# Two float32r parts in place of three bf16 parts around a mixture of experts, paired rows in the down weights, and eight cache copies issued at other places

## The chip, the cores and the metric

The kernel runs on one core of one Trainium2 chip. The metric is the device time of one execution in microseconds (us). A measurement of this kernel is the median of several runs; the three runs of the kernel before the change spread over 0.24%.

## The reference, cut to what matters

One inference step of a small decoder: 256 prompt tokens and 32 sample tokens (288 rows of 1024 features) go through an even layer (recurrent branch and windowed attention), a mixture of experts, an odd layer (three dilated attentions) and a second mixture of experts. The part that the change touches is this:

```python
scores = jax.nn.sigmoid(xf @ w_router)                    # 288 x 64
top_e  = group_limited_top_8(scores + router_bias)        # 8 of 64 experts per token
gate   = scores[top_e] / sum(scores[top_e]) * 2.5
def expert_block(xb, e):
    hb = jax.nn.silu(xb @ w_gate[e]) * (xb @ w_up[e])     # 1024 -> 256
    return hb @ w_down[e]                                 # 256 -> 1024
routed = segment_sum(expert_outputs * gate)               # back to the tokens
out    = routed + (silu(xf @ ws_gate) * (xf @ ws_up)) @ ws_down
```

All inputs and outputs are float32, and 64 experts of 3 MB each are read in both layers. The step also returns the key and value caches of the sample sequences, shifted by four rows: most of each cache is copied from one place in HBM to another.

## The kernel before, in words

**Order of the work.** Even layer, LayerNorm, routing and shared expert (`moe_route_pe`, `moe_shared_pe`, L1186 to L1261), experts (`moe_pairs_*`, L1441 to L1755), odd layer (`od_stage_*`, `od_dec_*`), then routing, shared expert and experts of the second layer. Every engine has its own program; they meet by semaphores.

**The expert loop.** An iteration handles four experts as two pairs, q = 0 and q = 1; there are 16 iterations per layer. A pair fills the 128 rows of the array with two experts of at most 64 tokens each. On TensorE (PE) one iteration consists of:

- `gather_pe` (L1494): the tokens of four experts are picked out of the 288 by a product with a one-hot matrix `pm` (128 tokens by 192 slots). To keep float32 exactly, the tokens stand in `xb` as three bf16 parts. A chunk of 128 features takes 7 products (3 parts of two full token tiles and one tile that holds the 3 parts of the 32 samples); 8 chunks make 56 products of 192 columns (L1503), once per iteration.
- `turn_pe` (L1512): the one-hot matrix turned round, with the gates (L1520).
- `down_pe` (L1548) and `up_pe` (L1524): the expert weights in float32 (L1558, L1536).
- `hidden_pe` (L1540): two transposes (L1544).
- `scatter_pe` (L1562): expert outputs are added to the tokens by a product with `pgt`. The outputs stand in `yb` as three bf16 parts, so a pair takes 12 products of 512 columns for the 256 prompt tokens (L1574) and 12 products of 256 columns for the samples (L1567).

ScalarE (ACT) and VectorE (DVE) make the parts of the outputs in four steps in `parts` (L1656) and `outputs` (L1720): ACT rounds, DVE subtracts, ACT rounds, DVE subtracts. GpSimd (POOL) builds `pm` for the next iteration in `slots_of` (L1461 to L1486): L1476 fills two bf16 halves, L1482 adds them. Each layer has 31 scatters of this kind and a last one in float32 (`scatter_last_pe`, L1576), and 16 gathers: 15 full iterations, a gather ahead of them and a step behind them.

**Ahead of the loop.** The parts of the tokens are made by ACT (`first_part` L388, L1418, L1419, L1427), DVE (`moe_rest_dve` L1435) and POOL (`moe_rest_pool` L1444), beside the routing on DVE (L1271 to L1302, then L1328 to L1363), which PE waits for at L1210. ACT's first part waits for the stores of the even layer's states (L387).

**Loads.** SyncE (SP) issues nearly all transfers in one program order, and each of them starts when those ahead of it are under way. A ring of four slots holds four experts. `expert` (L2361) issues gate and up weights (L2371) when the slot's `up_pe` is done and the down weights (L2378) when `down_pe` is done. A row of gate or up weights that goes to one partition is 8 KB of consecutive HBM; the down weights are two separate rows of 4 KB (L2358). `shift` (L2339) issues the cache copies (L2344): a copy of kind 3 is 4.1 MB, one of kind 2 is 2.1 MB. Four of kind 3 go out between the first expert loads of the first layer, two at L2452 and two at L2459, and four of kind 2 between those of the second layer, at L2526.

Of the kernel before, what the change touches and what calls it, by code (L numbers as in the profile page):

```python
# [20 lines left out]
BF16 = mybir.dt.bfloat16  # L21
ALU = mybir.AluOpType
# [140 lines left out]
def build(nc, a, o):  # L163

    ctx = ExitStack()
    with ctx:
# [13 lines left out]
        xT = sb("xT", [P, NC, NTP])  # L180
        mixT = sb("mixT", [P, 8, NT])
# [15 lines left out]

        arena = sb("arena", [P, 16900])

        def cut(sizes, base=0):  # L200
            views, at = {}, base
            for name, shape in sizes:
# [4 lines left out]
                elif len(shape) == 3:  # L207
# [17 lines left out]
        MO, _ = cut([("x_rest2", (D,)), ("ln", (D,)), ("yb", (3, D // 2)), ("y_rest", (D,)),  # L225
                     ("xb", (8, D // 2)), ("own_gate", (2,)), ("gsum", (18,)), ("h", (DE,)), ("hT", (2, P)),
                     ("sg", (DE,)), ("pgt", (2, NT // 2)), ("pm", (3, REGION // 2)), ("cur", (3, 4)), ("slots", (CAP,)), ("pad", (20,)), ("grest", (3, NE)), ("gparts", (9, NE // 2)),
                     ("wr", (NC, NE)), ("lgt", (NTP,)), ("rb", (NE,)), ("scores", (3, NE)), ("biased", (3, NE)), ("top", (24, 8)),
                     ("gs", (3, 8)), ("gt", (3, 64)), ("eq", (3, 64)), ("rank", (3, 8)), ("t8", (3, 8)),
                     ("rep", (3, NE)), ("sel", (3, NE)), ("gate", (3, NE)), ("pos", (3, NE)), ("cnt", (16,)), ("counts", (66,)),  # L230
                     ("own", (NE,)), ("lead", (NE,)), ("ends", (NE,)), ("lead_sel", (3, NE)), ("rows", (NE // 2,)), ("tab", (CAP,)),
                     ("eo", (2, 3, REGION // 2)), ("xg", (NC, REGION))])

        MO["shg"], MO["sh"] = (MO["yb"].rearrange("p k n -> p (k n)")[:, k * 2 * NT:(k + 1) * 2 * NT].rearrange(
# [10 lines left out]
        f_samp, ln_scratch = MO["y_rest"], MO["ln"]  # L245
        xb = MO["xb"].rearrange("p k n -> p (k n)").bitcast(BF16).rearrange("p (k n) -> p k n", k=8)
        x_rest = [mixT[:, :, :].rearrange("p j t -> p (j t)")[:, t * D:(t + 1) * D] for t in range(2)] + [MO["x_rest2"]]
        yb = MO["yb"].rearrange("p k n -> p (k n)").bitcast(BF16).rearrange("p (k n) -> p k n", k=3)
        pgt = MO["pgt"].rearrange("p q n -> p (q n)").bitcast(BF16).rearrange("p (q n) -> p q n", q=2)
        pm = MO["pm"].rearrange("p t n -> p (t n)").bitcast(BF16).rearrange("p (t n) -> p t n", t=3)  # L250
# [913 lines left out]
        PM_STEPS, PM_DONE, FIRST = 12, 10, 0  # L1164
# [13 lines left out]
        s_plast = sem("s_plast")  # L1178
        pgt_last = MO["wr"].rearrange("p c e -> p (c e)")[:, 0:NT]
# [24 lines left out]
        def moe_pos_pe(pe, L):  # L1204

            pe.wait_ge(s_sel, 3 * L + 1)
# [11 lines left out]
        def moe_shared_pe(pe, L):  # L1218
# [4 lines left out]
            for j in range(2):  # L1223
                for c in range(NC):
                    ins = pe.matmul(ps[:, 4 + j, 0:NT], wg[:, c, j * P:(j + 1) * P], xT[:, c, 0:NT], start=c == 0,
# [4 lines left out]
                for c in range(NC):  # L1230
                    if j == 1 and c == 4:
                        moe_pos_pe(pe, L)
                    ins = pe.matmul(ps[:, 6 + j, 0:NT], wu[:, c, j * P:(j + 1) * P], xT[:, c, 0:NT], start=c == 0,
# [90 lines left out]
        def moe_pos_dve(v, L):  # L1324
# [1397 lines left out]
```

## Time and profile before

| | us |
|---|---|
| median of 3 runs | 1598.1 |
| lowest and highest run | 1594.96 and 1598.79 |
| span of the profiled execution, first to last instruction | 1589.5 |
| TensorE busy | 1529.5 (96%) |
| VectorE, ScalarE, GpSimd busy | 507.4, 420.3, 288.9 |
| moved by DMA | 540.70 MB, mean 340 GB/s |

The profiled execution has a span and no run time of its own; it lies 8.6 us below the median. A busy engine is one with an instruction in flight, so 96% says that PE is hardly ever empty, and not that it works at its best. The first expert loop lies at 192 to 715 us, the odd layer at 724 to 998 us, the second loop at 1050 to 1573 us.

### The profile page before, as it was taken

What the parts mean: (1) busy time and instruction counts of PE and PEld (TensorE: products, weight loads), DVE (VectorE), ACT (ScalarE), POOL (GpSimd) and SP (SyncE); (2) the same over time, 40 slices, a digit from 0 to 9 for tenths busy, and PEclk for the clock granted to TensorE, in tenths of its full rate; (3) what the DMA queues carried; (4) which work ended last, traced back from release to release, by engine and by line L of the source; (5) the groups of instructions that cost most, each with busy time, mean ns of one, the idle gap of its engine ahead of it and who ended that gap; (6) DMA issues with size and microseconds to landing.
All of it is one profiled execution on the core that took longest, in us unless ns stands there. A gap on an engine that the chain in (4) does not pass through costs nothing.

```text
span 1589.5 us, 26348 instructions
## 1 busy us (share of the span) xinstructions
PE 1529.5 (96%) x9766; PEld 817.1 (51%) x9828; DVE 507.4 (32%) x1345; ACT 420.3 (26%) x848; POOL 288.9 (18%) x623
## 2 busy tenths in 40 slices
PE   9898999999999999999999899999999999999996
PEld 7564544544445444447578776645444454444442
DVE  2636622222222222223023333742223222222224
ACT  1254222222222222222022332512222222222223
POOL 0000323222232223100000300132223222232200
PEclk9999999999999999999999999999999999999998
DMA  9998999999999999975288486999999999999991
GB/s 313 339 333 306 369 399 390 388 377 370 384 386 389 374 367 388 388 300 203 89 323 302 178 301 226 403 366 418 383 368 388 387 389 375 367 388 384 391 373 44
DMA packets 107040, 540.70 MB, mean 340 GB/s; under 512 B 10805, under 2 KB 14773, under 8 KB 72820
## 3 DMA queue, kind: packets, MB, share of 16 engines
q1 hardware_dynamic: 105264, 536.76, 86.8%
q0 software_dynamic: 1664, 3.26, 0.6%
q8 instruction: 30, 0.49, 0.1%
q14 instruction: 14, 0.11, 0.0%
q10 hardware_dynamic: 68, 0.08, 0.0%
HBM read 535.63 MB, written 59.58 MB: 374 GB/s over the span
## 4 chain that ended last, share of the span: by engine, by line
PE 89%; DVE 6%; issue 2%; ACT 2%; DMA 1%; POOL 0%; DVEq 0%; ACTq 0%
PE ps L1536 28%; PE ps L1558 14%; PE ps L1574 10%; PE ps L1503 9%; PE ps L1887 6%; PE ps L548 3%; PE ps L1846 3%; PE ps L2141 2%; PE ps L1567 2%; PE ps L1520 1%; PE ps L2041 1%; PE ps L1544 1%; PE ps L2157 1%; PE ps L2200 1%; PE ps L2222 1%
## 5 line engine op out<-in xcount | busy, mean ns | idle before, releaser
L1536 PE MATMUL ps<-ring,arena 128*64 128x512 f32 x2048 | 450.4, 592 | 0.0
L1536 PEld LDWEIGHTS ps<-ring,arena 128*64 128x64 f32 x2048 | 147.1, 137 | 291.4 <-issue 291.4
L1558 PE MATMUL ps<-ring,arena 128*64 128x512 f32 x1024 | 233.8, 598 | 1.3 <-ACT arena L1653 1.3
L1574 PE MATMUL ps<-arena 128*128 128x512 bf16 x682 | 162.2, 379 | 9.9 <-issue 9.9
L1476 POOL TENSOR_SCALAR arena<-arena 128x64 bf16<-128x64 f32 x360 | 168.3, 493 | 6.0 <-POOLq L1472 6.0
L1482 POOL TENSOR_TENSOR arena<-arena 128x576 bf16<-128x576 bf16 x30 | 38.3, 1277 | 682.3 <-PE ps L1520 682.3
L1503 PE MATMUL ps<-arena 128*128 128x192 bf16 (+1 forms) x1792 | 159.3, 246 | 1.9 <-issue 1.1
L1503 PEld LDWEIGHTS ps<-arena 128*128 128x128 bf16 (+1 forms) x1792 | 150.2, 98 | 11.1 <-issue 3.6
L1660 ACT ACTIVATE arena<-ps 128x512 bf16<-128x512 f32 x124 | 74.0, 597 | 221.3 <-PE ps L1558 221.3
L1725 DVE TENSOR_TENSOR arena<-ps,arena 128x512 f32<-128x512 f32 x124 | 85.8, 692 | 146.3 <-ACT arena L1660 146.3
L1737 DVE SCALAR_TENSOR_TENSOR arena<-arena,ps 128x256 f32<-128x256 f32 x64 | 30.7, 480 | 304.4 <-ACT arena L1669 304.4
L1705 DVE CAST arena<-ps 128x256 bf16<-128x256 f32 x64 | 27.2, 425 | 313.0 <-PE ps L1520 313.0
L1558 PEld LDWEIGHTS ps<-ring,arena 128*64 128x64 f32 x1024 | 67.9, 136 | 113.3 <-issue 109.8
L1647 ACT ACTIVATE arena<-ps 128x384 f32<-128x384 f32 x128 | 62.9, 491 | 212.8 <-PE ps L1503 212.8
L1574 PEld LDWEIGHTS ps<-arena 128*128 128x128 bf16 x744 | 67.7, 98 | 79.6 <-issue 13.1
L1669 ACT ACTIVATE arena<-ps 128x256 f32<-128x256 f32 x64 | 24.5, 383 | 315.8 <-PE ps L1536 315.8
L1887 PE MATMUL ps<-xT,ring 128*128 128x288 f32 x384 | 96.1, 407 | 0.9 <-PE ps L1895 0.5
L1730 DVE TENSOR_TENSOR arena<-arena 128x512 bf16<-128x512 f32 x124 | 87.3, 706 | 4.8
L1887 PEld LDWEIGHTS ps<-xT,ring 128*128 128x128 f32 x384 | 71.9, 190 | 21.1 <-issue 1.3
L1665 ACT ACTIVATE arena<-arena 128x512 bf16<-128x512 f32 x124 | 77.6, 626 | 14.9 <-DVE arena L1725 14.9
L548 PE MATMUL ps<-xT,ring 128*128 128x288 f32 x224 | 60.0, 420 | 0.0
L548 PEld LDWEIGHTS ps<-xT,ring 128*128 128x128 f32 x224 | 42.4, 195 | 10.6
(350 smaller groups left out, 1308.8 us busy)
## 6 DMA issues: line engine op xcount, KB each, us to landing
ring<-in_w_exp_gate SPq DMA_DIRECT2D x128, 1024.0 KB, 8.7
ring<-in_w_exp_up SPq DMA_DIRECT2D x128, 1024.0 KB, 10.8
ring<-in_w_exp_down SPq DMA_DIRECT2D x128, 1024.0 KB, 7.7
out_dil_kv_sample<-in_cache_dil_kv SPq DMA_DIRECT2D x8, 4080.0 KB, 33.5
ring<-in_w_in_odd SPq DMA_DIRECT2D x6, 3072.0 KB, 13.9
out_dil_kv_sample<-in_cache_dil_kv SPq DMA_DIRECT2D x8, 2032.0 KB, 22.0
ring<-in_cache_dil_kv SPq DMA_DIRECT2D x4, 2048.0 KB, 9.6
ring<-in_cache_dil_kv SPq DMA_DIRECT2D x32, 256.0 KB, 9.0
```

Source lines behind the costliest of these rows:

```text
L548: ins = pe.matmul(ps[:, 4 + k % 2, 0:NT], w[:, c, k * P - 768 * m:(k + 1) * P - 768 * m], xT[:, c, 0:NT], start=c == 0, stop=c == NC - 1)
L1476: ins = pool.tensor_scalar(eo[:, k, t, WINDOWS[e]:WINDOWS[e] + CAP], slots, cur[:, t, e:e + 1], None, ALU.is_equal)
L1503: ins = pe.matmul(ps[:, TOK_A + k % 2, (c % 2) * REGION:(c % 2 + 1) * REGION], xb[0:m, tile, c * P:(c + 1) * P], pm[0:m, tile // 3, :], st ...
L1536: ins = pe.matmul(ps[64 * u:64 * u + CAP, WORK, :], MO["xg"][:, c, WINDOWS[2 * q + u]:WINDOWS[2 * q + u] + CAP], w[:, c], start=c == 0, st ...
L1558: ins = pe.matmul(ps[64 * u:64 * u + CAP, TOK_A + hf, :], MO["hT"][:, j, 64 * u:64 * u + CAP], w[:, j, hf * BANK:(hf + 1) * BANK], start=j ...
L1574: pe.matmul(ps[:, 2 * t + hf, :], pgt[:, q, t * P:(t + 1) * P], yb[:, part, hf * BANK:(hf + 1) * BANK], start=False, stop=False)
L1647: act.activation(MO["xg"][:, 2 * k:2 * k + 2, :], ps[:, TOK_A + k % 2, 0:2 * REGION].rearrange("p (c s) -> p c s", c=2), ACT.Copy).then_in ...
L1660: act.activation(yb[:, 0, hf * BANK:(hf + 1) * BANK], ps[:, TOK_A + hf, :], ACT.Copy).then_inc(s_yb[L], 1)
L1665: act.activation(yb[:, 1, half], MO["y_rest"][:, half], ACT.Copy).then_inc(s_yb[L], 1)
L1725: v.tensor_tensor(MO["y_rest"][:, half], ps[:, TOK_A + hf, :], yb[:, 0, half], ALU.subtract).then_inc(s_yc[L], 1)
L1730: v.tensor_tensor(yb[:, 2, half], MO["y_rest"][:, half], yb[:, 1, half], ALU.subtract).then_inc(s_yc[L], 1)
L1887: ins = pe.matmul(ps[:, bank, 0:NT], w[:, c, b_ * P:(b_ + 1) * P], xT[:, c, 0:NT], start=c == 0, stop=c == NC - 1)
```

## The change

Three things change.

1. **Parts.** Tokens (`xp`) and expert outputs (`yy`) stand as two float32r parts, the one-hot matrices `pm` and `pgt` are float32r. A gather takes 5 products a chunk in place of 7 (40 in place of 56 an iteration), a scatter 8 of 512 columns in place of 12. The samples are scattered in float32 from `y` itself: 4 products of 256 columns in place of 12 in bf16. The outputs' parts take three steps: ACT copies `y` out of PSUM, ACT rounds, DVE subtracts. The tokens' parts take two: ACT rounds (L388), DVE subtracts; ACT's seven later copies and POOL's three subtractions go. `turn_pe` keeps a bf16 copy `pmb` of `pm`, made by one more POOL addition per iteration and, for the first gather, by one more DVE copy. The copy `pgt_last` goes.
2. **Down weights.** A partition gets two neighbouring rows, 8 KB in one piece. For this `hidden_pe` and `moe_shared_pe` take every second column.
3. **Copies.** The four copies of kind 3 (samples 4 to 7) are issued behind the loads of the first four weight slots of the odd layer, ahead of the load of `c_prompt`; the four of kind 2 behind the odd layer's cache loads of samples 0 to 3, ahead of the waits and loads of its decode part.

```diff
-            act.activation(xb[rows, part_at(t, 0)], x_tok[rows, t, :], ACT.Copy).then_inc(s_xb, 1)
+            act.activation(xp[rows, 2 * t, :], x_tok[rows, t, :], ACT.Copy).then_inc(s_xb, 1)
...
-                    ins = pe.matmul(ps[:, 4 + j, 0:NT], wg[:, c, j * P:(j + 1) * P], xT[:, c, 0:NT], start=c == 0,
+                    ins = pe.matmul(ps[:, 4 + j, 0:NT], wg[:, c, j:DE:2], xT[:, c, 0:NT], start=c == 0,
...
-            for part in range(1, 3):
-                v.tensor_copy(pos[NSA * part:NSA * (part + 1), 2, :], pos[0:NSA, 2, :]).then_inc(s_rt[L], 1)
-                ch.n += 1
-            v.wait_ge(s_rt[L], ch.n)
+            ch(v.tensor_copy(pos[NSA:2 * NSA, 2, :], pos[0:NSA, 2, :]))
...
             ch(ins)
+            v.sem_inc(s_sel, 1)
+            ch(v.tensor_copy(pmb, full(pm[:, :, :])))
             v.sem_inc(s_sel, 1)
...
         def moe_rest_dve(v, L):
 
             for t in range(3):
-                rows = slice(0, ROWS[t])
-                v.wait_ge(s_xb, 10 * L + t + 1)
-                v.tensor_tensor(x_rest[t][rows], x_tok[rows, t, :], xb[rows, part_at(t, 0)],
-                                ALU.subtract).then_inc(s_rest, 1)
-
-        def moe_rest_pool(pool, L):
...
+                m = ROWS[t]
+                lo = xp[0:P, 2 * t + 1, :] if t < 2 else xp[NSA:2 * NSA, 4, :]
+                v.wait_ge(s_xb, 3 * L + t + 1)
+                v.tensor_tensor(lo, x_tok[0:m, t, :], full(xp[0:m, 2 * t, :]), ALU.subtract).then_inc(s_rest, 1)
...
+            pool.memset(full(xp[2 * NSA:P, 4, :]), 0.0).then_inc(s_xz, 1)
...
-                pool.tensor_tensor(pm, eo[:, 0], eo[:, 1], ALU.add).then_inc(s_pm[L], 1)
-                pool.wait_ge(s_pm[L], PM_STEPS * i + 10)
+                pool.tensor_tensor(pm[:, :, :], eo[:, 0], eo[:, 1], ALU.add).then_inc(s_pm[L], 1)
+                pool.tensor_tensor(pmb, eo[:, 0], eo[:, 1], ALU.add).then_inc(s_pm[L], 1)
+                pool.wait_ge(s_pm[L], PM_STEPS * i + 11)
...
-                for tile in range(7):
-                    m = 3 * NSA if tile == 6 else P
+                for tile in range(5):
                     ins = pe.matmul(ps[:, TOK_A + k % 2, (c % 2) * REGION:(c % 2 + 1) * REGION],
-                                    xb[0:m, tile, c * P:(c + 1) * P], pm[0:m, tile // 3, :],
-                                    start=tile == 0, stop=tile == 6)
+                                    xp[:, tile, c * P:(c + 1) * P], pm[:, tile // 2, :],
+                                    start=tile == 0, stop=tile == 4)
...
-                ins = pe.transpose(ps[:, WORK, j * P:(j + 1) * P], MO["h"][:, j * P:(j + 1) * P], ident)
+                ins = pe.transpose(ps[:, WORK, j * P:(j + 1) * P], MO["h"][:, j:DE:2], ident)
...
-            pe.wait_ge(s_yc[L], 4 * n + 4)
-            for part in range(3):
-                for d in range(4):
-                    pe.matmul(ps[32 * d:32 * d + 32, ACC_SAMPLES, 0:256], pgt[:, q, 2 * P:NT],
-                              yb[:, part, 256 * d:256 * d + 256], start=False, stop=False)
+            pe.wait_ge(s_yb[L], 4 * n + 2)
+            for d in range(4):
+                pe.matmul(ps[32 * d:32 * d + 32, ACC_SAMPLES, 0:256], full(pgt[:, q, 2 * P:NT]),
+                          MO["y"][:, 256 * d:256 * d + 256], start=False, stop=False)
+            pe.wait_ge(s_yc[L], 2 * n + 2)
             for t in range(2):
                 if t and between:
                     between()
-                for part in range(3):
+                for part in range(2):
                     for hf in range(2):
                         pe.matmul(ps[:, 2 * t + hf, :], pgt[:, q, t * P:(t + 1) * P],
-                                  yb[:, part, hf * BANK:(hf + 1) * BANK], start=False, stop=False)
+                                  yy[:, part, hf * BANK:(hf + 1) * BANK], start=False, stop=False)
...
+            pe.wait_ge(s_xb, 3 * (L + 1))
+            pe.wait_ge(s_rest, 3 * (L + 1))
+            pe.wait_ge(s_xz, L + 1)
...
-                    v.tensor_tensor(yb[:, 2, half], MO["y_rest"][:, half], yb[:, 1, half],
+                    v.tensor_tensor(yy[:, 1, half], MO["y"][:, half], full(yy[:, 0, half]),
                                     ALU.subtract).then_inc(s_yc[L], 1)
...
-                        (ring[:, slot, 4096:6144].rearrange("p (j n) -> p j n", j=2), wd.rearrange("(j p) n -> p j n", p=P))]
+                        (ring[:, slot, 4096:6144].rearrange("p (j n) -> p j n", j=2), wd.rearrange("(p j) n -> p j n", j=2))]
...
             expert(0, 0, 0, True)
-            shift(3, (4, 5))
...
             gain_bias(1, a["ln2_g"][0], a["ln2_b"][0])
-            shift(3, (6, 7))
             expert(0, 0, 3, True)
...
                 load(1, m, in_cols(a["w_in_odd"][0], m, 6 * 768))
+            shift(3, range(4, NB))
             sp.wait_ge(s_ln, LN_ALL * 2)
             sp.dma_start(gbf[:, 0:9 * P], a["c_prompt"]).then_inc(s_dp, 16)
...
                 elif b == 2:
                     shift(2, (2, 3))
+            shift(2, range(4, NB))
             sp.wait_ge(s_ot, 2 + 8)
             sp.wait_ge(s_kst[1], 16 * 12)
...
             gain_bias(3, a["ln2_g"][1], a["ln2_b"][1])
-            shift(2, range(4, NB))
             expert(1, 0, 3, True)
```

## Rows read from the trace of the kernel before

**Rows 1.** The page: the chain that ended last, by engine.
```profile
PE 89%; DVE 6%; issue 2%; ACT 2%; DMA 1%; POOL 0%; DVEq 0%; ACTq 0%
```

**Rows 2.** The chain, part of one iteration: start, us, what.
```profile
608.02 0.44 PE ps L1567 x12
...
608.62 2.54 PE ps L1574 x11
611.16 2.33 PE ps L1503 x28
...
619.99 6.87 PE ps L1536 x32
```

**Rows 3.** Windows of one iteration: us, busy (x) of five engines, PEclk, DMA, GB/s.
```profile
205.03:238.04 33.01, 32.69 (x216) 15.05 (x216) 8.57 (x22) 8.07 (x16) 8.11 (x19) 1.00 1.01 410
...
568.20:601.20 33.00, 32.68 (x216) 14.99 (x216) 8.52 (x22) 8.06 (x16) 8.14 (x18) 1.00 0.95 381
```

**Rows 4.** Waits of the SP queue: us in total, times, longest.
```profile
SPq L2378 <- PE ps L1558: 437.9, 60, 9.8
```

**Rows 5.** DMA of one iteration (602 to 635 us), then of 610 to 618 us.
```profile
DMA packets 2241, 12.59 MB, mean 381 GB/s; under 512 B 192, under 2 KB 192, under 8 KB 1216
...
DMA packets 493, 3.36 MB, mean 420 GB/s; under 512 B 48, under 2 KB 48, under 8 KB 118
```

**Rows 6.** Float32 products on the chain outside the loop: start, us, what.
```profile
179.23 0.57 PE ps L1251 x8
...
729.92 0.61 PE ps L334 x8
...
809.52 7.76 PE ps L1887 x32
...
899.69 2.82 PE ps L2041 x24
```

**Rows 7.** Shapes of two of those lines: instructions, busy us, mean ns, idle before.
```profile
L334 PEld LDWEIGHTS ps<-square,x_tok 32*128 32x128 f32 x32 | 2.3, 136 | 2.0 <-issue 1.5 <-DVE x_tok L465 0.3 <-DVE xT L343 0.2
...
L2041 PE MATMUL ps<-arena 128*128 128x64 f32 x144 | 17.7, 277 | 0.0
```

**Rows 8.** Timeline of DVE and POOL in one iteration.
```profile
621.28 1.47 DVE L1730 TENSOR_TENSOR arena<-arena 128x512 bf16<-128x512 f32 x2
...
630.68 1.28 POOL L1482 TENSOR_TENSOR arena<-arena 128x576 bf16<-128x576 bf16 x1 [23.59 <-PE ps L1520]
```

**Rows 9.** Timeline ahead of the loops: a store's waiter, routing beside POOL, PE's wait.
```profile
144.14 1.06 ACT L388 ACTIVATE arena<-x_tok 128x1024 bf16<-128x1024 f32 x1 [1.86 <-DMA out_lru_conv_sample<-arena]
...
1020.77 2.21 DVE L1285 TENSOR_TENSOR arena<-arena 128x192 f32<-128x192 f32 x1
...
1025.22 0.36 DVE L1287 TENSOR_TENSOR arena<-arena,misc 128x192 f32<-128x192 f32 x1
...
1022.73 2.23 POOL L1444 TENSOR_TENSOR arena<-arena 32x1024 f32<-32x1024 f32 x1
...
1030.22 0.88 PE L1210 MATMUL ps<-arena,square 128*128 128x64 f32 x6 [0.94 <-DVEq L1303]
```

**Rows 10.** Timeline of SP in the odd layer: issues.
```profile
700.24 15.81 SPq L2337 DMA_DIRECT2D ring<-in_w_in_odd  x4
729.10 0.37 SPq L2468 DMA_DIRECT2D gb<-in_c_prompt  x1
754.77 45.24 SPq L2337 DMA_DIRECT2D ring<-in_w_in_odd  x2
...
896.18 1.65 SPq L2337 DMA_DIRECT2D ring<-in_cache_dil_kv  x3
921.25 1.77 SPq L2495 DMA_DIRECT2D arena<-in_cache_dil_kv  x4
```

**Rows 11.** PE in the odd layer: first prompt scores (chain), fifth block of keys (timeline).
```profile
803.92 0.87 PE ps L2018 x12
...
928.53 2.06 PE L2141 MATMUL ps<-square,arena 128*128 128x128 f32 x16
```

More of the change, by code:

```diff
@@ L21 @@
 BF16 = mybir.dt.bfloat16
+F32R = mybir.dt.float32r
 ALU = mybir.AluOpType
@@ L180, in build @@
         xT = sb("xT", [P, NC, NTP])
+        mix_at = -(-nc.sbuf_base // 32) * 32
         mixT = sb("mixT", [P, 8, NT])
@@ L195, in build @@
         row_head = misc[:, MISC - NH:MISC]
+        arena_at = -(-nc.sbuf_base // 32) * 32
         arena = sb("arena", [P, 16900])
@@ L224, in build @@
         OD["k"] = OD["qk"][:, 1].rearrange("p g (i t) -> p g i t", t=NT)
[L225 to L232, printed above, removed]
@@ L234, in build @@
-        MO["shg"], MO["sh"] = (MO["yb"].rearrange("p k n -> p (k n)")[:, k * 2 * NT:(k + 1) * 2 * NT].rearrange(
+        XP_AT, PM_AT, PGT_AT, WR_AT = 2 * D, 7 * D, 7 * D + 3 * REGION, 10496
+        MO, _ = cut([("ln", (D,)), ("y", (D,)), ("xp", (5, D)), ("pm", (3, REGION)), ("pgt", (2, NT)),
+                     ("eo", (2, 3, REGION // 2)), ("h", (DE,)), ("hT", (2, P)), ("sg", (DE,)), ("own_gate", (2,)),
+                     ("pmb", (3, REGION // 2)), ("gsum", (18,)), ("cur", (3, 4)), ("slots", (CAP,)), ("pad", (20,))])
@@ new lines, in build @@
+        late, _ = cut([("wr", (NC, NE)), ("lgt", (NTP,)), ("rb", (NE,)), ("scores", (3, NE)), ("biased", (3, NE)),
+                       ("top", (24, 8)), ("grest", (3, NE)), ("gparts", (9, NE // 2)),
+                       ("gs", (3, 8)), ("gt", (3, 64)), ("eq", (3, 64)), ("rank", (3, 8)), ("t8", (3, 8)),
+                       ("rep", (3, NE)), ("sel", (3, NE)), ("gate", (3, NE)), ("pos", (3, NE)), ("cnt", (16,)),
+                       ("counts", (66,)), ("own", (NE,)), ("lead", (NE,)), ("ends", (NE,)), ("lead_sel", (3, NE)),
+                       ("rows", (NE // 2,)), ("tab", (CAP,)), ("xg", (NC, REGION))], WR_AT)
@@ new lines, in build, with rounded @@
+        MO.update(late)
+        def rounded(name, shape, at):
+            return nc.alloc_sbuf_tensor_at(name, [P] + shape, F32R, offset=at)
+        xp = rounded("xp", [5, D], arena_at + 4 * XP_AT)
+        pm = rounded("pm", [3, REGION], arena_at + 4 * PM_AT)
+        pgt = rounded("pgt", [2, NT], arena_at + 4 * PGT_AT)
+        yy = rounded("yy", [2, D], mix_at)
+        full = lambda ap: ap.bitcast(F32)
+        MO["shg"], MO["sh"] = (mixT[:, :, :].rearrange("p j t -> p (j t)")[:, k * 2 * NT:(k + 1) * 2 * NT].rearrange(
@@ L244, in build @@
         gparts = MO["gparts"].rearrange("p k n -> p (k n)").bitcast(BF16).rearrange("p (t k n) -> p t k n", t=3, k=3)
[L245 to L250, printed above, removed]
+        pmb = MO["pmb"].rearrange("p t n -> p (t n)").bitcast(BF16).rearrange("p (t n) -> p t n", t=3)
+        f_samp, ln_scratch = MO["y"], MO["ln"]
         eo_flat = MO["eo"].rearrange("p k t n -> p (k t n)")
@@ L1397, in moe_shared_dve @@
                 v.tensor_tensor(MO["sh"][:, j, :], MO["shg"][:, j, :], ps[:, 6 + j, 0:NT], ALU.mult).then_inc(s_sh, 1)
-        def part_at(t, part):
-            return 3 * t + part if t < 2 else 6 + part
         def moe_act_head(act, L):
@@ L1413, in moe_act_head @@
                            ACT.Sigmoid).then_inc(s_sc, 1)
-            for t in range(3):
-                rows = slice(0, ROWS[t])
-                act.wait_ge(s_rest, 6 * L + t + 1)
-                act.activation(xb[rows, part_at(t, 1)], x_rest[t][rows], ACT.Copy).then_inc(s_xb, 1)
-            act.activation(xb[NSA:2 * NSA, 6], x_rest[2][0:NSA], ACT.Copy).then_inc(s_xb, 1)
             for j in range(2):
@@ L1519, in turn_pe @@
                     first = WINDOWS[2 * q + u]
-                    ins = pe.matmul(ps[CAP * u:CAP * u + CAP, turn_bank(q), at:at + w], pm[0:m, t, first:first + CAP],
+                    ins = pe.matmul(ps[CAP * u:CAP * u + CAP, turn_bank(q), at:at + w], pmb[0:m, t, first:first + CAP],
                                     turn_b[0:m, q, t, P - m:P + 6], start=True, stop=True)
@@ L1749, in last @@
             def last(n, q, it):
-                v.tensor_copy(pgt_last, pgt[:, q, :]).then_inc(s_plast, 1)
+                pass
             over_pairs(v, L, first, step, last)
```

56 lines of the change are left out of this document (19 added, 37 removed).

## The prediction

> **What bounds it now.** I read the chain by engine first: PE holds 89% of it [rows 1]. The chain inside an expert iteration is unbroken PE work, from samples and scatter through gather to down and up [rows 2], and the windows of single iterations all last 33.0 us at full granted clock, with 32.7 us of PE busy [rows 3]; the 30 full iterations of both layers repeat this to 0.01 us. So 30 x 33.01 = 990 of 1589.5 us are a PE-bound loop. SP's own waits come next: its down loads alone wait 437.9 us for PE [rows 4], so the transfers wait for PE and not the other way. But DMA is close behind: an iteration moves 12.59 MB, which at the 420 GB/s of a stretch of pure 8 KB rows takes 30.0 us [rows 5], and at the 410 GB/s of the first full iteration, where DMA had a backlog, 30.7 us [rows 3]. PE can get about 2.5 us an iteration faster before DMA sets the period. Weights are issued about half an iteration ahead of use, so DMA may be late by some us without a stall; what counts is its work per iteration.
>
> I make the sum against the profiled span, 1589.5 us; the median, 1598.1, lies 8.6 us above it, and I add that at the end. Under 0.3% (some 5 us) nothing can be told from no change here.
>
> **Scatter.** 12 products of 512 columns take 2.54 us (one record is missing), 0.212 us each [rows 2]. No row shows a float32r product. From below it could cost as much as the bf16 one, from above as much as a float32 one, which is two instructions of 242 ns at 288 columns each [rows 6], four times as many passes. I take one pass, by the row that is nearest, the bf16 scatter of the same shape: parts that are rounded beforehand leave nothing that a second pass could add. Four products fewer save 0.85 us a pair, 1.70 an iteration. The samples become 4 float32 products in 8 instructions; the same shape takes 0.57 us at the shared expert [rows 6] against 0.44 now [rows 2]: +0.13 a pair, +0.26 an iteration (bounds 0 and +0.4).
>
> **Gather.** 56 products of 192 columns, two stretches like the one shown, take 4.66 us, 83 ns each [rows 2], just their columns. The 40 new ones stream 80 ns each too, but their 128-column weight loads are four bytes wide. Float32 products with 64 columns, where the load must be the limit, come every 118 ns (24 in 2.82 us) [rows 6, 7]; that is two weight loads per product, high and low. Transposes, with one load of 128 float32 columns each, come every 76 ns (8 in 0.61 us) [rows 6, 7]. A float32r product has one load, so the transposes are nearer, and the load hides behind the 80 ns. I take 83 ns: 3.33 us, -1.33 an iteration. The ends are 83 and 118 ns with one pass (-1.33, +0.06), and 320 with four.
>
> **Period.** PE: 33.01 - 1.70 + 0.26 - 1.33 = 30.24 us. DMA: 30.0 to 30.7, nearer the first, since down rows of 8 KB make all packets like those of the 420 GB/s stretch. I take 30.4 us; 30 x 2.61 = 78.3 us. The two scatters outside full iterations give 2 x 0.72 = 1.4 and the two first gathers 2.7.
>
> **What else moves in the loop, at nothing.** The outputs' parts now end after three steps in place of four; the old chain ended at 622.75 us and PE scatters at 626.9, behind 6.87 us of `up_pe` [rows 2, 8], so the new wait on DVE has a cover of some 4 us; without it the chain would cost what it overruns. POOL adds one addition of 1.28 us to an iteration in which it waited 23.6 us [rows 8]; behind it stand `gates_of` and, through it, `turn_pe`, at 12 us' distance. Transposing and loading every second column may double a weight load: from 0 to +0.2 us a pair, +14 us in all; I take 0, as no row shows a stride and loads run ahead of the products.
>
> **Ahead of the loops.** POOL's three subtractions go. Beside them two successive DVE steps of routing took 2.2 us each, of which the first stands there, where one of the same size took 0.36; the one shown ended 0.25 us after POOL's turn from one subtraction to the next [rows 9], so I read it as waiting for POOL. That is some 3.7 us less on DVE in each layer, of which PE can use only the 0.94 us that it waits for routing [rows 9]. In the first layer ACT's first part waited 1.86 us for a store that sat behind cache copies [rows 9]; without them it should land earlier. The new DVE copy of `pmb` (three times 192 columns, so up to 1.1 us) stands ahead of the second half of the shared expert, which in layer 1 eats most of the 0.94. Together -3.2 us (bounds 0 and -5).
>
> **Copies, queue by queue.** In the first layer SP is moved past four issues only. In the odd layer 16.7 MB go ahead of `c_prompt` (issued at 729.1) and of the next weight slot (754.8) [rows 10]. The four slot loads ahead of them, 12.6 MB from 700.2 on, take 31 us at 410 GB/s; the copies end 41 us later, near 772. `c_prompt` then lands some 35 us later than now, but its first user is DVE after the first scores at 803.9 [rows 11]; the slot of 754.8 is read one whole projection after that. Both are covered, by 30 us; PE would stall by the excess if not. The 8.3 MB of kind 2 stand behind the loads of 896.2 and would end near 924. POOL's stores of that time may wait among them, as the store above did, and SP waits for these stores ahead of the loads now issued at 921.25 [rows 10]; behind SP stand the keys that PE needs at 928.5 [rows 11]. A delay of 3 us is nearly all slack: +1 us (0 to +4).
>
> **Sum.** -78.3 - 1.4 - 2.7 - 3.2 + 1 = -84.6: a span of 1505 and a median of 1513.
>
> **Rivals.**
>
> *Weight loads set the gather.* If a float32r load takes as long as the float32 loads, 118 ns, the gather gains nothing; PE's period is 31.63 us and DMA stays hidden: 30 x 1.38 + 1.4 + 2.2 = 45 us, so 1553. For it: these loads are as wide as float32's [rows 7]. Against: the transposes' 76 ns. By the Trainium skill's page "TensorE: Matmul & The Clock Gate", section "LDWEIGHTS (loading the stationary operand)", a load takes its columns divided by 1.2 GHz, 107 ns for 128, and the section on Fast Weight Load grants float32 no gain; by that the gather would cost 4.28 us and the time would be an estimated 1540. The transposes' row disagrees with 107 ns, and no run here shows a float32r load.
>
> *Float32r streams more than once.* Then the mechanism turns against the kernel. It decides at the gather: with scatter and samples settled at -1.44 us, any price above (4.66 + 1.44) / 40 = 152 ns a product makes the loop slower. If narrow products of 192 columns pay float32's four passes, 320 ns, a gather costs 12.8 us, the period is 39.7 and the time 1812; with two passes in gather and scatter alike (163 and 427 ns) the period is 36.9 and the time near 1718. For it: every float32 product in the trace does that [rows 6]. Against: a transpose, float32 in one instruction, takes 76 ns with its load, so four-byte operands alone don't force a second pass.
>
> *DMA does not follow.* If transfers under a shorter period keep their mean of 381 GB/s, the period stays 33.0 and only the heads and what lies outside full iterations gain: -1.4 - 2.7 - 3.2 + 1, so 1592. For it: DMA is already 95% busy [rows 3]. Against: 410 GB/s with a backlog in the same loop [rows 3]; the gaps that make the mean 381 come from waiting for PE [rows 4]. The skill's page "DMA: Bandwidth & Descriptors", section "Specifications", puts the limit of one core at about 358 GB/s; by that an iteration would need an estimated 35 us and nothing could be gained. This trace disagrees: 381 GB/s as a mean and 420 in a stretch.
>
> **How the numbers follow.** The forecast has 0.47: 1499 (DMA at 420, samples free, strides free) to 1530. The weight-load rival 0.26, 1540 to 1570 with the strides' bound. DMA that does not follow 0.08, spread over 1565 to 1597, half of it within 0.3%. More than one pass 0.19, at 1700 or above. Faster: 0.47 + 0.26 + 0.04 = 0.77; same 0.04; slower 0.19. Leaving out the slow case, the range from 1499 to 1575 holds the first two and a little of the third. The forecast's own range is 1499 to 1530.
>
> **What would show it.** In the changed profile: windows of one iteration at 30.2 to 30.7 us; the scatter's chain row at 8 products in 1.7 us, the gather's at 20 in 1.67; samples at 0.57; SP's wait for down loads cut by more than half; DMA near 1.00 with no gaps; packets under 8 KB down to some 190 an iteration; no L1285 over 1 us; ACT's wait at L388 gone; DMA busy through 730 to 772 us. Wrong would be: gather products at 118 ns or at 160 and more, PE idle ahead of L1536 for the ring, a wait of DVE for `c_prompt`, or PE idle at about 928 us.

## The result, and the profile after

| | before | changed |
|---|---|---|
| median of the runs, us | 1598.04 (4 runs, 1594.96 to 1598.79) | 1570.16 (4 runs, 1564.68 to 1575.86) |
| ratio | | 0.9831, 95% interval 0.9803 to 0.9859 |
| span of the profiled execution, us | 1589.5 | 1562.8 (that run's time is 1564.7, the lowest of the four) |

The change gains 28 us at the median, 26.7 us between the two profiled spans. The forecast was 85 us: the sign was right and the stated range holds the result, but it lies near the upper end, where the rival "Weight loads set the gather" stood, and the forecast's own range (1499 to 1530) misses it.

To see where the time went, cut both spans at the same five places. These are rows of the chain of the kernel before (start, us, what): first `up_pe` of layer 0, first product of the odd layer's projection, last products of its output projection in the chain, first `up_pe` of layer 1.

```profile
192.27 7.04 PE ps L1536 x32
...
724.29 2.82 PE ps L1846 x8
...
997.09 1.73 PE ps L2222 x4
...
1050.31 7.04 PE ps L1536 x32
```

The same four in the changed kernel, whose line numbers here are 12 to 16 lower:

```profile
190.71 7.04 PE ps L1524 x32
...
704.99 2.82 PE ps L1830 x8
...
989.06 1.73 PE ps L2206 x4
...
1041.55 7.04 PE ps L1524 x32
```

A cut ahead of the first head is the even layer's output projection; the view of one line gives the start of its first and last instruction (before, then changed):

```profile
L1118 PE MATMUL ps<-ring,mixT x64: 592/592/697, 107.7 to 146.0; 128*128 128x512 f32 x64
```
```profile
L1130 PE MATMUL ps<-ring,mixT x64: 592/592/1062, 105.6 to 146.5; 128*128 128x512 f32 x64
```

| stage | before, us | changed, us | difference | forecast |
|---|---|---|---|---|
| start to the last even output product | 146.0 | 146.5 | +0.5 | 0 |
| head of layer 0, to its first `up_pe` | 46.3 | 44.2 | -2.1 | -5.9 for both heads, the first gathers among it |
| loop of layer 0 | 532.0 | 514.3 | -17.7 | -79.7 for both loops |
| odd layer | 274.5 | 285.8 | +11.3 | +1 |
| head of layer 1 | 51.5 | 50.8 | -0.7 | (above) |
| loop of layer 1 to the end | 539.2 | 521.3 | -17.9 | (above) |

So two things went wrong: the loops gain 35.6 us where 79.7 were forecast, and the odd layer loses 11.3 us where 1 was.

**The loop.** The window of one iteration of the changed kernel, which answers to [rows 3] (us, busy and instructions of five engines, granted clock, DMA share, GB/s):

```profile
235.36:267.22 31.86, 31.86 (x187) 15.49 (x184) 5.76 (x18) 7.85 (x16) 9.64 (x20) 1.00 0.97 397
```

PE is busy for the whole 31.86 us at full granted clock, so PE still sets the period; DMA has gaps (0.97). What PE does in it is the chain of this iteration, which answers to [rows 2]: L1524 is `up_pe`, L1554 the samples, L1562 the scatter, L1491 the gather, L1532 the transposes of the hidden layer.

```profile
235.36 6.87 PE ps L1524 x32
242.23 0.57 PE ps L1554 x8
242.80 2.06 PE ps L1562 x8
244.86 2.21 PE ps L1491 x20
247.07 0.28 PE ps L1532 x2
247.36 2.21 PE ps L1491 x20
249.57 0.37 PE ps L1508 x6
...
260.39 0.57 PE ps L1554 x8
260.96 1.14 PE ps L1562 x4
262.11 0.23 PE ps L1532 x2
262.33 0.94 PE ps L1562 x4
```

The gather's 40 products take 4.42 us, 111 ns each, where 83 were forecast. The scatter with the samples takes 5.28 us over the two pairs; before it was 6.28 (0.44, a gap of 0.16 and 2.54, twice) [rows 2]. The sum of the differences, -0.24 for the gather, -1.00 for scatter and samples and +0.07 for the transposes (0.51 in place of 0.22 twice), is -1.17 against 33.01 - 31.86 = 1.15 measured.

**The odd layer.** SP's own waits, and the chain around the longest of them:

```profile
SPq L2477 <- DMA out_dil_kv_sample<-arena: 32.5, 1, 32.5
```
```profile
890.02 23.52 DMA out_dil_kv_sample<-arena
...
914.95 6.88 DMA arena<-in_cache_dil_kv
```

SP stands at L2477 for one store of POOL, issued at 890.0 and landed at 913.5; only then does it issue the keys that [rows 10] showed at 921.25. In the kernel before, SP was through with these stores earlier and stood another 10.1 us for a transpose of PE:

```profile
SPq L2495 <- PE ps L2048: 10.1, 1, 10.1
```

So the keys now go out 208.6 us after the first projection product, in place of 197.0: 11.7 us later, though the stores were late by some 20. PE's timeline shows who pays (in brackets the idle time before, and what ended it):

```profile
916.91 2.38 PE L2125 MATMUL ps<-square,arena 128*128 128x128 f32 x8 [7.29 <-DMA arena<-in_cache_dil_kv]
```

The windows of the whole odd layer, before and changed, part its 11.3 us:

```profile
724.29:998.82 274.53, 263.77 (x1831) 190.13 (x1832) 76.66 (x149) 62.14 (x127) 26.89 (x56) 0.99 0.61 226
```
```profile
704.99:990.79 285.80, 267.56 (x1831) 192.30 (x1832) 76.57 (x149) 62.14 (x127) 26.90 (x56) 0.96 0.85 306
```

PE is idle for 7.5 us more (18.2 in place of 10.8), nearly all of it the wait above. It is also busy for 3.8 us more with the same 1831 products, at a mean granted clock of 0.96 in place of 0.99: behind the stall, from 914.0 to 924.2 us, the granted clock is 0.50 (1.2 GHz), and the 8 products above take 2.38 us where [rows 11] has 16 in 2.06.

SP's timeline gives the reason: behind the cache loads of 876.9, four copies of kind 2 are issued at 878.6, ahead of POOL's stores. The view of DMA from 880 to 925 us shows what a 16 KB store then takes from issue to landing (count, size, median us):

```profile
876.89 1.65 SPq L2321 DMA_DIRECT2D ring<-in_cache_dil_kv  x3
878.59 2.50 SPq L2328 DMA_DIRECT2D out_dil_kv_sample<-in_cache_dil_kv  x4
...
913.61 1.77 SPq L2479 DMA_DIRECT2D arena<-in_cache_dil_kv  x4
```
```profile
out_dil_kv_sample<-arena POOLq DMA_DIRECT2D x3, 16.0 KB, 21.7
```

The four copies themselves land 16.7 to 32.6 us after their issue, the last at 913.1 us; POOL's stores land between them, and the last of the stores 0.4 us after the last copy.

**The heads.** The routing step that took 2.21 us beside POOL's subtractions [rows 9] and its neighbour of 2.16 us now take 0.36 each (the one at L1298 is shown: count, min/median/max ns, first and last start), and ACT's wait for a store is gone. A new wait has come in the shared expert, 1.6 us in each layer (waits of PE: us in total, times, longest):

```profile
L1298 DVE TENSOR_TENSOR arena<-arena,misc x2: 357/358/359, 161.7 to 1013.5; 128x192 f32<-128x192 f32 x2
```
```profile
PE ps L1256 <- DVE mixT L1407: 3.3, 2, 1.6
```

### The profile page after: what moved, and what is told of

It is laid out like the page before. It is cut to its first block, busy times and chain, and to the rows that moved or that the text cites. A ratio compares the mean times of both kernels' runs of the same rounds, so it can differ in the third digit from the quotient of the medians.

```text
span 1562.8 us, 24190 instructions
## 1 busy us (share of the span) xinstructions
PE 1503.6 (96%) x8820; PEld 833.6 (53%) x8820; DVE 411.4 (26%) x1219; ACT 399.6 (26%) x834; POOL 324.7 (21%) x649
## 4 chain that ended last, share of the span: by engine, by line
PE 89%; DVE 6%; DMA 2%; ACT 1%; issue 1%; POOL 1%; SPq 0%; DVEq 0%; POOLq 0%
PE ps L1524 28%; PE ps L1546 15%; PE ps L1491 9%; PE ps L1562 8%; PE ps L1871 6%; PE ps L560 3%; PE ps L1830 3%; PE ps L1554 2%; DMA out_dil_kv_sample<-arena 2%; PE ps L1508 1%; PE ps L2125 1%; PE ps L1532 1%; PE ps L1236 1%; DVE x_tok L461 1%; PE ps L2184 1%
## 5 line engine op out<-in xcount | busy, mean ns | idle before, releaser
L1524 PE MATMUL ps<-ring,arena 128*64 128x512 f32 x2048 | 450.4, 592 | 0.0
L1524 PEld LDWEIGHTS ps<-ring,arena 128*64 128x64 f32 x2048 | 147.1, 137 | 291.2 <-issue 291.0
L1464 POOL TENSOR_SCALAR arena<-arena 128x64 bf16<-128x64 f32 x360 | 177.4, 515 | 6.0 <-POOLq L1460 6.0
L1470 POOL TENSOR_TENSOR pm<-arena 128x576 fp32r<-128x576 bf16 x30 | 38.3, 1276 | 608.8 <-PE ps L1508 608.8
L1491 PE MATMUL ps<-pm,xp 128*128 128x192 f32 x1280 | 154.9, 275 | 2.1 <-issue 1.2
L1491 PEld LDWEIGHTS ps<-pm,xp 128*128 128x128 f32 x1280 | 150.5, 192 | 6.6 <-issue 3.8
L1562 PE MATMUL ps<-yy,pgt 128*128 128x512 f32 x496 | 139.3, 414 | 0.0
L1714 DVE TENSOR_TENSOR yy<-arena,yy 128x512 fp32r<-128x512 f32 x124 | 80.3, 689 | 221.5 <-ACT yy L1654 221.5
L1649 ACT ACTIVATE arena<-ps 128x512 f32<-128x512 f32 x124 | 74.0, 597 | 210.4 <-PE ps L1546 210.4
L1562 PEld LDWEIGHTS ps<-yy,pgt 128*128 128x128 f32 x496 | 86.3, 189 | 39.6 <-issue 25.5
L1694 DVE CAST pgt<-ps 128x256 fp32r<-128x256 f32 x64 | 27.2, 425 | 278.1 <-PE ps L1508 278.1
L1654 ACT ACTIVATE yy<-arena 128x512 fp32r<-128x512 f32 x124 | 70.6, 621 | 0.0
```

What stands on the lines that cost most here:

```text
L1464: ins = pool.tensor_scalar(eo[:, k, t, WINDOWS[e]:WINDOWS[e] + CAP], slots, cur[:, t, e:e + 1], None, ALU.is_equal)
L1491: ins = pe.matmul(ps[:, TOK_A + k % 2, (c % 2) * REGION:(c % 2 + 1) * REGION], xp[:, tile, c * P:(c + 1) * P], pm[:, tile // 2, :], start= ...
L1524: ins = pe.matmul(ps[64 * u:64 * u + CAP, WORK, :], MO["xg"][:, c, WINDOWS[2 * q + u]:WINDOWS[2 * q + u] + CAP], w[:, c], start=c == 0, st ...
L1562: pe.matmul(ps[:, 2 * t + hf, :], pgt[:, q, t * P:(t + 1) * P], yy[:, part, hf * BANK:(hf + 1) * BANK], start=False, stop=False)
L1649: act.activation(MO["y"][:, hf * BANK:(hf + 1) * BANK], ps[:, TOK_A + hf, :], ACT.Copy).then_inc(s_yb[L], 1)
L1654: act.activation(yy[:, 0, half], MO["y"][:, half], ACT.Copy).then_inc(s_yb[L], 1)
```

## The experiments

Theory 1, formed from this profile: the 128-column float32r weight load, not the columns, sets the gather; DMA has room to spare, so paired rows bring nothing here; and the copies of kind 2 stall the odd layer through POOL's stores while their move saves the loops nothing.

### What sets the gather's 111 ns

Half the load, all columns (in all iterations but the first):

```diff
-ins = pe.matmul(ps[:, TOK_A + k % 2, (c % 2) * REGION:(c % 2 + 1) * REGION],
-                xp[:, tile, c * P:(c + 1) * P], pm[:, tile // 2, :],
+m = P if it is FIRST else P // 2
+ins = pe.matmul(ps[0:m, TOK_A + k % 2, (c % 2) * REGION:(c % 2 + 1) * REGION],
+                xp[:, tile, c * P:c * P + m], pm[:, tile // 2, :],
```

> The changed kernel; in all iterations but the first the gather's products load 64 columns of weights in place of 128 (rows 64 to 127 of the gathered result are left out), with 192 columns streamed as before. Theory 1 (the weight load sets the gather's 110 ns): 80 to 90 ns a product, 20 products in 1.6 to 1.8 us in place of 2.21. Rival (a float32r product costs its columns and a fixed overhead, whatever it loads): 2.21 us stays.

And all of the load, half the columns:

```diff
-                xp[:, tile, c * P:(c + 1) * P], pm[:, tile // 2, :],
+                xp[:, tile, c * P:(c + 1) * P], pm[:, tile // 2, 0:REGION // 2],
```

> The changed kernel; in all iterations but the first the gather's products stream 96 columns in place of 192 (half of the slots are left out), with full weight loads. Theory 1 (weight load): 20 products still take 2.1 to 2.25 us, and the iteration stays within 0.1 us of 31.86. Rival (columns and an overhead): 60 to 75 ns a product, 1.2 to 1.5 us, iteration near 30.4 us.

The chains of one iteration, half the load first (L1492 is the gather in both):

```profile
274.75 1.78 PE ps L1492 x20
...
276.80 1.76 PE ps L1492 x20
```
```profile
280.45 2.17 PE ps L1492 x20
...
282.94 2.17 PE ps L1492 x20
```

Half the columns changes nothing (2.17 for 2.21 us, iteration 31.82 us); half the load takes the product from 111 to 88 ns and the iteration to 30.93 us. The load sets the gather, and the rival falls in both runs. With 64 columns of weights the product is back at about its 192 streamed columns, which at the 0.46 ns a column found below are 88 ns.

One row warns of reading the wrong number. The run with half the columns took 2078.3 us, not for any slower instruction: its altered results send layer 1 through more iterations, and `up_pe` runs 3072 times where 2048 are usual. Its iteration can be read, its total can't.

```profile
L1525 PE MATMUL ps<-ring,arena x3072: 592/592/643, 194.5 to 2051.9; 128*64 128x512 f32 x192
```

### What a float32r column costs, and how fast DMA can go

```diff
-pe.matmul(ps[:, 2 * t + hf, :], pgt[:, q, t * P:(t + 1) * P],
-          yy[:, part, hf * BANK:(hf + 1) * BANK], ...
+pe.matmul(ps[:, 2 * t + hf, 0:256], pgt[:, q, t * P:(t + 1) * P],
+          yy[:, part, hf * BANK:hf * BANK + 256], ...
```

> The changed kernel with the scatter's float32r products streaming 256 of their 512 columns (half of each row of the result is left out). In the changed kernel one follows the next after 232 ns, where bfloat16 took 214. If those 18 ns are a fixed cost of a float32r product: 125 ns each now. If float32r streams 9% slower: 116 ns. If it is the weight load of 190 ns that must be through before the next product: 190 ns or more. PE then needs some 30.0 us for an iteration (29.9 to 30.2). If DMA can deliver an iteration in 30.0 to 30.7 us as I forecast, the iteration ends there; if not, it stays above 31 us with PE waiting for the ring ahead of its up products.

Chain rows of a scatter group that follows the transposes, and the window of one iteration:

```profile
289.00 0.34 PE ps L1532 x2
289.34 0.47 PE ps L1562 x4
```
```profile
310.85:340.97 30.12, 30.12 (x186) 14.59 (x184) 5.76 (x18) 7.86 (x16) 9.66 (x19) 1.00 1.01 421
```

Four products of 256 columns take 0.47 us, 118 ns each; with 512 columns four took 0.94, 235 ns each. The difference is 0.46 ns a column. For bfloat16, [rows 2] has to be read with two lines of the page of the kernel before (instructions, busy us, mean ns, idle time before):

```profile
L1574 PE MATMUL ps<-arena 128*128 128x512 bf16 x682 | 162.2, 379 | 9.9 <-issue 9.9
L1574 PEld LDWEIGHTS ps<-arena 128*128 128x128 bf16 x744 | 67.7, 98 | 79.6 <-issue 13.1
```

There are 744 loads and 682 products: each of the 62 scatters lacks one product's record, and the idle 9.9 us are 0.16 for each, so the gap of 0.16 us in the old chain is the place of that product. The 2.54 us behind it are ten steps from start to start and the 0.379 us of the last product: 0.216 us a step, 0.42 ns a column. Nearly all of the scatter's excess thus grows with the columns, little of it is fixed, and the weight load of 111 ns hides behind 256 columns. So float32r streams once, but some 9% slower a column.

One part does not grow with them. The view of one line for one scatter behind the samples (count, min/median/max ns), with 512 columns and with 256, has one product, the first, that takes some 0.1 us longer than the median in both:

```profile
L1562 PE MATMUL ps<-yy,pgt x8: 392/396/502, 242.7 to 244.5; 128*128 128x512 f32 x8
```
```profile
L1562 PE MATMUL ps<-yy,pgt x8: 277/282/385, 271.0 to 272.0; 128*128 128x256 f32 x8
```

The second line is the more useful one. At a period of 30.12 us PE is still busy all the time, and DMA follows at 421 GB/s. DMA would not have stood in the way of the forecast's 30.24 us.

### Paired down rows

```diff
-wd.rearrange("(p j) n -> p j n", j=2))]
+wd.rearrange("(j p) n -> p j n", p=P))]
...
-pe.transpose(..., MO["h"][:, j:DE:2], ident)
+pe.transpose(..., MO["h"][:, j * P:(j + 1) * P], ident)
```

and contiguous columns likewise in the shared expert's two products.

> The changed kernel with unpaired down rows: packets of 4 KB again, contiguous columns for the transposes and the shared expert. Theory 1 (PE bounds the loop, DMA has some 1 us an iteration to spare): iteration 31.80 us, the two transposes 0.22 or 0.23 us in place of 0.28 and 0.23, time 0 to 3 us less than the changed kernel. Rival (4 KB packets hold DMA at the 381 GB/s of the kernel before): iteration 33.0 us, time 30 us or more above the changed kernel.

Measured: 1566.21 us, ratio 0.9827 (0.9809 to 0.9845), which can't be told from the changed kernel's. One iteration, its DMA, and the first of the two pairs of transposes in its chain (the other takes 0.22 us too):

```profile
318.01:349.79 31.78, 31.78 (x187) 15.36 (x185) 5.76 (x18) 7.85 (x16) 9.64 (x19) 1.00 0.97 396
```
```profile
DMA packets 2245, 12.61 MB, mean 396 GB/s; under 512 B 194, under 2 KB 194, under 8 KB 1218
```
```profile
280.02 0.22 PE ps L1532 x2
```

With 1218 small packets an iteration, as before the change [rows 5], DMA carries 396 GB/s where it carried 381: the rate was set by PE's period, not by the packets. Paired rows bring nothing at this period; the strided columns cost 0.08 us an iteration. (A shorter period, at which 8 KB rows might tell, was not run with small packets.)

### The copies

The changed copies alone, in the kernel before:

```diff
-            shift(3, (4, 5))
...
-            shift(3, (6, 7))
...
+            shift(3, range(4, NB))
             sp.wait_ge(s_ln, LN_ALL * 2)
...
+            shift(2, range(4, NB))
             sp.wait_ge(s_ot, 2 + 8)
...
-            shift(2, range(4, NB))
             expert(1, 0, 3, True)
```

> The kernel before with the eight copies at the changed kernel's places and nothing else. Theory 1: odd stage 274.5 + 11.3 = 285.8 us, the heads shorter by at most 2 us, the iteration still 33.0 us; 8 to 11 us slower, ratio 1.005 to 1.007. Theory 2 (moving the copies frees the heads): ratio 0.997 to 1.001.

The same lines turned round, in the changed kernel:

> The changed kernel with its arithmetic, but the eight copies again among the first expert loads. Theory 1 (the copies of kind 2 hold POOL's stores, SP behind them, and PE behind SP; they give nothing back elsewhere, since the loops are bound by PE): the odd stage, from the first product of the projection to the end of the last output product, falls from 285.8 us to 274.5 us as in the kernel before; the two heads get 0 to 2 us longer; the iteration stays at 31.86 us; ratio to the kernel before 0.973 to 0.978. Theory 2 (the copies, back among the expert loads, make the first iterations wait for DMA and cost there what they cost in the odd stage): odd stage 274.5 us as well, but heads and first iterations 8 us or more longer; ratio 0.980 to 0.986, as the changed kernel.

Kind 2 spread:

```diff
             shift(3, range(4, NB))
+            shift(2, (6, 7))
...
-                    shift(2, (0, 1))
+                    shift(2, (0, 1, 4))
                 elif b == 2:
-                    shift(2, (2, 3))
-            shift(2, range(4, NB))
+                    shift(2, (2, 3, 5))
```

> The changed kernel with the four copies of kind 2 spread over earlier, emptier places of the odd stage: two behind the copies of kind 3, one each with the second and the third cache load. Theory 1 (only what shares the queue at the time of POOL's stores matters): odd stage 274.5 to 277 us, heads as in the changed kernel, ratio 0.973 to 0.977. Rival (16.7 MB of kind 3 ahead are part of the delay, or the cache loads behind the spread copies come late): odd stage 280 us or more, ratio 0.979 or above.

And kind 2 behind the key loads that SP issues once POOL's stores are through:

```diff
-            shift(2, range(4, NB))
...
                 sp.dma_start(chunk_of(b, 4), rows_of(b, 4)).then_inc(s_g1[b], 16)
+            shift(2, range(4, NB))
```

> The changed kernel with the four copies of kind 2 issued behind the four key loads that follow POOL's stores, in place of ahead of both. Theory 1 (POOL's stores stand among the copies' packets, and SP waits for the stores): the 16 KB stores land in 13 us or less in place of 21.7, SP gets through its wait by some 905 us, and the stall of 7.3 us ahead of the key transposes goes; but what SP issues behind the copies (the mask, the output weights, the keys of the last four samples) now stands behind 8.3 MB, about 20 us, so PE waits there, 5 us or more: odd stage 278 to 290 us. Rival (the queue, not the stores, is the delay: any 8.3 MB in this stretch costs the same): the same stall ahead of the same products, odd stage 286 to 290 us with the stores at 20 us or more.

The odd layer is cut as above, by the rows of the projection's first product and the output projection's last:

| kernel | ratio to before (95%) | odd layer, us | SP's wait for POOL's stores, us |
|---|---|---|---|
| copies_only | 1.0077 (1.0059 to 1.0096) | 285.5 | 32.4 |
| copies_back | 0.9784 (0.9766 to 0.9802) | 274.1 | 13.3 |
| copies_spread | 0.9758 (0.9740 to 0.9775) | 274.9 | 13.2 |
| copies_after_keys | 0.9937 (0.9916 to 0.9958) | 301.3 | 13.3 |

In the rows with 13 us, SP then waits on for PE, as before the change. Two ratios lie just outside what was expected: 1.0077 (1.005 to 1.007) and 0.9784 (0.973 to 0.978).

Moving the copies alone makes the kernel before slower by 12 us, with the same stall (PE's waits, then for `copies_spread` the 16 KB stores of 880 to 925 us):

```profile
PE ps L2141 <- DMA arena<-in_cache_dil_kv: 9.8, 3, 8.3
```
```profile
out_dil_kv_sample<-arena POOLq DMA_DIRECT2D x3, 16.0 KB, 1.8
```

With the copies spread, the same stores land in 1.8 us in place of 21.7, SP's wait is back at 13.2 (that is POOL coming late, not DMA), and the odd layer is back at 274.9 us. That the copies of kind 3, 16.7 MB, remained where the change had put them shows that they cost nothing there, within 0.4 us. Theory 1 holds for the odd layer. What the copies cost in the head of layer 0 stays open. From the last even output product to the first `up_pe`, `copies_only` takes 44.8 us where the kernel before took 46.3, so moving them alone shortens it: the store of [rows 9] lands in 1.8 us there, as in the changed kernel. `copies_back` takes 44.1 us, as the changed kernel, but that profile can't show the opposite: that store again takes 11.3 us to land, while the even layer came 6.8 us later in that execution (below), so that ACT waits for it only 0.53 us in place of 1.86.

`copies_after_keys` was a surprise in size. The stores land in 1.8 us, SP gets through at 901.8 as expected and the stall ahead of L2125's keys of the first four samples goes, but another comes:

```profile
PE ps L2125 <- DMA ring<-in_cache_dil_kv: 24.2, 1, 24.2
```

PE now waits 24.2 us for the next keys, which SP issues behind the copies; the odd layer is 15 us longer than in the changed kernel, beyond the 290 expected. So the stores were the delay, against the rival. But 8.3 MB belong to neither side of this point: what is issued behind them, by whichever engine, is late by some 20 us.

### A version that beats the kernel before and the changed one

Spread copies and unpaired rows together, with the changed kernel once more beside it on the same chip:

> The changed kernel with both edits that stood alone: kind 2 spread as in copies_spread, down rows unpaired as in rows_plain. If the two are independent, as the stages say: iteration 31.77 us, both loops 1.2 us shorter than in the changed kernel, odd stage 274.5 to 277 us; 2 to 3 us less than copies_spread, 13 to 14 us less than the changed kernel; ratio to the kernel before 0.972 to 0.976. Rival (4 KB packets together with the spread copies crowd the odd stage or the first iterations): no less than copies_spread, ratio 0.977 or above.

> The changed kernel unaltered, as the base of the other two on the same chip. Ratio to the kernel before 0.980 to 0.986; odd stage, from the first projection product to the last product of the output projection, 286 to 290 us; iteration 31.86 us.

`spread_plain`: 1550.94 us, ratio 0.9740 (0.9725 to 0.9755). `changed_again`: 1568.38 us, ratio 0.9863 (0.9839 to 0.9887). The profiled span of `spread_plain` is 1550.5, 2.6 us under that of `copies_spread` (1553.1), as expected of 30 iterations that are 0.08 us shorter; its odd layer takes 274.8 us. The two ratios, 0.9740 and 0.9758, have overlapping intervals, so against `copies_spread` only the stages show the gain. The gain over the changed kernel, 17 us at the medians, is more than the 13 to 14 expected. Why isn't shown: `changed_again`'s profiled execution (1573.7 us) lies 5.3 us above its median. It shows how far executions of one program differ: its odd layer takes 288.3 us, and it reaches its last even output product only at 153.2 us, 6.7 later than the first profile of the same program.

```profile
L1130 PE MATMUL ps<-ring,mixT x64: 592/592/1061, 112.4 to 153.3; 128*128 128x512 f32 x64
```
```profile
L1130 PE MATMUL ps<-ring,mixT x64: 592/592/1057, 112.4 to 153.2; 128*128 128x512 f32 x64
```

The first of these lines is `copies_back`, the second `changed_again`. In both, the mean granted clock from 40 to 80 us is 0.87 where the first profile of the changed kernel has 1.00; past this point their heads and loops agree with it to 0.2 us. What separates the profiled spans of `copies_back` (1557.6 us) and `copies_spread` (1553.1) lies in this start, 153.3 against 147.9 us; that the place of the copies made it is not shown, as the changed kernel has both starts.

## Why the prediction was wrong, point by point

**What bounds the kernel: right.** PE, in every iteration of every run, down to a period of 30.12 us. The rival "DMA does not follow" falls: 395 to 397 GB/s at 31.86 us, 421 at 30.12.

**Gather: the step that failed.** The prediction said: "A float32r product has one load, so the transposes are nearer, and the load hides behind the 80 ns. I take 83 ns". The loads set the pace, 111 ns a product, and the 192 columns hide behind them: -0.24 us an iteration in place of -1.33, 33 of the 44 us that the loops fell short, and 2.6 more at the first gathers. Nor was 83 ns within reach: with half the load, the columns took 88. The mistake lies in the row that was chosen. The 76 ns came from 8 transposes in 0.61 us [rows 6], and the row of their loads says 32x128 [rows 7]: they load 32 rows, those of the samples, and stream 32 columns. Two rows above it in the same chain stand 8 transposes of a full tile:

```profile
727.11 0.87 PE ps L334 x8
```

The view by shapes, of the line's products, tells the two apart (instructions, busy us, mean ns):

```profile
L334 PE MATMUL ps<-square,x_tok 128*128 128x128 f32 x64 | 8.6, 278 | 2.3 <-DVE x_tok L465 1.3 <-DVE stats L462 0.5 <-ACT xT L2595 0.3
L334 PE MATMUL ps<-square,x_tok 32*128 32x32 f32 x32 | 2.8, 223 | 0.7 <-ACT xT L2595 0.3 <-DVE x_tok L465 0.2
```

Eight in 0.87 us are 109 ns each: one load of 128x128 four-byte weights and 128 columns to stream, less than the gather's 192. That row, of the same shape as the gather's loads, priced them to 2 ns. The forecast also set the transposes against the estimate of 107 ns by the Trainium skill's page "TensorE: Matmul & The Clock Gate", section "LDWEIGHTS (loading the stationary operand)", and let the transposes win; with the full tile's row there would have been nothing to decide. The measured 111 ns agrees with the estimate within 4%.

**Scatter: right in kind, off in size.** One pass, as forecast. But a product of 512 float32r columns takes 235 ns where 212 was taken, 0.37 us over the 16 of an iteration, so scatter and samples give 1.00 us in place of 1.44: 13 us over the loops. The samples' +0.13 a pair is exact (0.57 for 0.44). The four products behind the samples take 0.20 us more than the other four (1.14 against 0.94 us); half of that is the longer first product. The kernel before had most of it too: its 0.16 us of gap and 2.54 us are 0.11 us more than twelve steps of 0.216.

**Period.** 30.24 + 1.09 (gather) + 0.44 (scatter) + 0.07 (strides) = 31.84 us; 31.86 was measured. The 30.4 that was taken as DMA's pace had no part in it.

**What was put at nothing in the loop.** DVE's outputs, POOL's additional addition and the waits on them show no idle PE: right. The strides cost 0.07 to 0.08 us an iteration, inside the bounds given.

**Heads: right.** -2.1 and -0.7, together -2.8, where -3.2 was forecast without the first gathers (which gave 0.1). The signs that were named are there: the routing steps at 0.36 us, the wait for a store gone. The 1.25 us wait of the shared expert in one layer became 1.6 in both; the added copy of `pmb`, 0.46 us, stands ahead of the step that it waits for.

**The odd layer: right mechanism, wrong size.** The prediction named the chain (copies, POOL's stores, SP, keys, PE), and then took "A delay of 3 us is nearly all slack: +1 us (0 to +4)". The 3 us are its end of the copies, "near 924", against SP's 921.25 [rows 10]. That end was too early: 28 us behind the cache loads of 896.2, where the changed kernel's last copy lands 36 us behind the same loads (876.9 to 913.1). Loads and copies together, 6.3 and 8.3 MB at the 410 GB/s used elsewhere, are 36 us; the loads were not counted in full. SP's keys were late by 11.7 us, as a delay reckoned with 36 us would have had it (932 against 921). Nor was it nearly all slack: PE stood idle 7.5 us more, and the low granted clock behind the stall, which no term held, goes with the other 3.8. The other two covers held: the first prompt scores come 79.6 us after the first projection product in both kernels, so the 16.7 MB of kind 3 are hidden.

**Rivals.** "Weight loads set the gather" was the right one, and with the measured terms its sum closes: 1553, less 9 for 111 ns in place of 118 (0.30 x 30), plus 13 for the scatter, 2 for the strides and 10 for the odd layer, is 1569 us; 1570.2 was measured. Its chance of 0.26 against 0.47 for the forecast rested on the row of the wrong shape. "Float32r streams more than once" is excluded by 118 ns for 256 columns.

## What to carry to other kernels

Price a weight load from a row with the same rows and columns: a chain row gives line and count, and only the view by shapes tells whether eight of them are full tiles. Going to fewer, wider parts pays where the products stream long (512 columns gained) and not where a 128x128 four-byte load is longer than the columns behind it (192 columns gained 5%). A bulk copy costs nothing by itself; ask which small transfer of any engine is issued behind it and who waits for that, and count from the end of all that is queued, the loads ahead of the copy included. A stall of PE can cost more than its length, in granted clock behind it.

## What the runs showed of the hardware that was not expected

- Transposes whose four-byte loads have 32 rows and 128 columns (and that stream 32 columns) come every 76 ns, those of full tiles (128 streamed) every 109. No run changes the rows alone, but a load of 32 rows does not hold its products to 109 ns.
- A float32r column streams in 0.46 ns (118 ns for 256, 235 for 512), bfloat16 in 0.42.
- A 16 KB store on POOL's queue takes 21.7 us to land (median of three) when 8.3 MB of copies have been issued on SP's queue ahead of it, and 1.8 us without them: a queue of its own does not spare it the wait.
- In a stall of 7.3 us without a product the granted clock falls to 0.50 and stays there for 10.2 us; with the same products, PE is busy 3.8 us longer over the odd layer.
- The same program's first 150 us differ by up to 7 us between executions, with granted clock of 0.87 or 1.00 from 40 to 80 us, while its loops repeat to 0.2 us in 514.
